# Latent attention: transposed scores in three fp32r products, with the output projection joined to it

## The edit

Scores are made transposed, with keys on partitions, so that their exponential is already what the values product takes; the transposes fall away. Queries and keys are split into a high and a low fp32r part, and three products are added up in PSUM. The negated row maximum enters as one more row of the contraction (row 96 of the queries, ones in the keys), and the causal mask as a product of an identity with a mask tile. The row maxima come from a first pass of the high parts alone, with queries on partitions, which runs up to two heads ahead; VectorE reduces it. A head has ten groups of at most 512 score columns. The values get a 65th column of ones, so that their product also holds the denominators; these go through DRAM to be inverted on 128 partitions and broadcast, and GpSimd scales the head's result and multiplies it into the gate. The output projection moves into the same stage: its first weights and most rows are split while the attention still runs, and its first 256 columns are summed row tile by row tile of the contraction. Helpers for loading and splitting weights, the set-up of constants and the moved buffers are left out below; `latent_queries` writes the values with a stride of 65.

```diff
+def out_bank(ps, u):
+    if u < NT:
+        return ps[:, 4 + u // 2, (u % 2) * OUT_N:(u % 2 + 1) * OUT_N]
+    return ps[:, u % 8, 0:OUT_N]
+def multiply_out(pe, ps, O):
+    def product(u, k):
+        t, w = u % NT, O["w"][(u // NT) % 2]
+        cols = slice(t * P, (t + 1) * P)
+        return multiply_split(pe, out_bank(ps, u), (O["high"][k][:, cols], O["low"][:, k, cols]), (w[:, 0, k, :], w[:, 1, k, :]), k == 0 and (u >= NT or u % 2 == 0), k == KT - 1 and (u >= NT or u % 2 == 1))
+    pe.wait_ge(O["w_split"], 2)
+    for k in range(KT):
+        pe.wait_ge(O["m_split"], k + 1)
+        for u in range(NT):
+            mm = product(u, k)
+            if k == KT - 1 and u % 2:
+                mm.then_inc(O["done"], 2)
+    for u in range(NT, OUT_CHUNKS * NT):
+        if u % NT == 0:
+            pe.wait_ge(O["w_split"], 2 * (u // NT) + 2)
+        if u >= 2 * NT:
+            pe.wait_ge(O["added"], u - 7)
+        elif u >= NT + 4:
+            pe.wait_ge(O["added"], 2 * (u - NT - 4) + 2)
+        for k in range(KT):
+            mm = product(u, k)
+        mm.then_inc(O["done"], 1)
...
-def latent_attention(nc, K, C, oT):
...
+def latent_attention(nc, K, C, oT, oT_at, den_dram, w_out, x_dram):
...
+    RING, SUMS, LAG = 3, 4, 2
+    E = C_QK + 1
...
+        plan = [[(0, 1, HALF)], [(0, 0, HALF)], [(1, 1, HALF)], [(1, 0, 3 * P)], [(2, 1, HALF)], [(2, 0, 2 * P), (3, 0, 2 * P)], [(3, 1, HALF)],
+                [(4, 1, HALF)], [(5, 1, 3 * P)], [(6, 1, 2 * P), (7, 1, 2 * P)]]
+        NGH = len(plan)
+        NG = NGH * C_HEADS
+        last_of = [NGH * h + NGH - 1 for h in range(C_HEADS)]
+        items = [(h, what) for h in range(C_HEADS) for what in ("k0", "k1", 0, 1, 2, 3, 4, 5, 6, 7, "row")]
+        PER_HEAD = len(items) // C_HEADS
+        def number(h, what):
+            return items.index((h, what))
+        step_items = [[] for g in range(NG + 1)]
+        for h, first, pace in [(1, 0, 2), (2, 5, 2)] + [(h, NGH * (h - 2), 1) for h in range(3, C_HEADS)]:
+            step_items[first] += [number(h, "k0"), number(h, "k1")]
+            for i in range(NT):
+                step_items[first + (1 + i // 2 if pace == 2 else 2 + i)].append(number(h, i))
+            step_items[first + (5 if pace == 2 else NGH)].append(number(h, "row"))
+        for g in range(NG):
+            step_items[g].sort()
+        row_step = {n: g for g in range(NG) for n in step_items[g] if items[n][1] == "row"}
+        COPY_LAG, INVERT_LAG, SCALE_LAG = 3, 6, 8
+        copy_at = {last_of[h] + COPY_LAG: h for h in range(C_HEADS)}
+        invert_at = {last_of[h] + INVERT_LAG: h for h in range(C_HEADS)}
+        scale_at = {last_of[h] + SCALE_LAG: h for h in range(C_HEADS)}
+        END = NG + SCALE_LAG
+        FREE = NGH * 10 + 2
+        out_loads_at = {FREE + 3 * p: p for p in range(4)}
+        out_weights_at = {FREE + 4 + 3 * p: p for p in range(4)}
+        KEYS_END = NGH * (C_HEADS - 2) + 3
+        out_rows_at = {FREE + 16: 0, KEYS_END: 1, KEYS_END + 1: 2, KEYS_END + 3: 3, KEYS_END + 5: 4, KEYS_END + 7: 5, last_of[13] + SCALE_LAG + 4: 6}
...
+        def bank_of(what):
+            return ps[:, 6:8, :].rearrange("p a n -> p (a n)") if isinstance(what, int) and what >= 4 else ps[:, 7 if what in ("k1", 1, 3) else 6, :]
+        def slot_free(n):
+            what = items[n][1]
+            return n - 1 if what in ("k1", 1, 2, 3) else n
+        def ring_free(engine, h):
+            if h >= RING:
+                engine.wait_ge(s_made, NGH * (h - RING + 1))
+        def pieces(units):
+            out, off = [], 0
+            for b, half, n in units:
+                out.append((b, half, (half + 1) * HALF - n, n, off))
+                off += n
+            return out, off
...
+                    if g - COPY_LAG in last_of:
+                        H = last_of.index(g - COPY_LAG)
+                        b = C_V if H % 2 == 0 else 0
+                        sp.wait_ge(copied_out, H + 1)
+                        sp.dma_start(den_dram[0, H:H + 1, :], cp[b:b + 1, H % 2, :]).then_inc(den_out, 16)
+                    if g - COPY_LAG - 1 in last_of:
+                        H = last_of.index(g - COPY_LAG - 1)
+                        sp.wait_ge(den_out, 16 * (H + 1))
+                        sp.dma_start(rt[:, H % 2, :], den_dram[0, H, :].rearrange("(p j) -> p j", p=P)).then_inc(den_in, 16)
+                    if g - INVERT_LAG in last_of:
+                        H = last_of.index(g - INVERT_LAG)
+                        sp.wait_ge(inverted, H + 1)
+                        sp.dma_start(den_dram[1, H, :].rearrange("(p j) -> p j", p=P), rt[:, H % 2, :]).then_inc(inv_out, 16)
+                    if g - INVERT_LAG - 1 in last_of:
+                        H = last_of.index(g - INVERT_LAG - 1)
+                        a = (H % 2) * C_V
+                        sp.wait_ge(inv_out, 16 * (H + 1))
+                        if H >= 2:
+                            sp.wait_ge(scaled, H - 1)
+                        sp.dma_start(rc[a:a + C_V, :], den_dram[1, H, :].partition_broadcast(C_V)).then_inc(inv_in, 16)
+                sp.wait_ge(v_made, NG)
+                for t in range(NT):
+                    sp.dma_start(K["X"][:, t, :], x_dram[t * P:(t + 1) * P, :]).then_inc(O["x_loaded"], 16)
+                for p in range(4, 2 * OUT_CHUNKS):
+                    load_out_weights(sp, O, w_out, p)
+                sp.wait_ge(O["x_loaded"], 16 * NT)
...
+                        pool.wait_ge(inv_in, 16 * (H + 1))
+                        pool.tensor_tensor(cp[rows, H % 2, :], cp[rows, H % 2, :], rc[rows, :], ALU.mult).then_inc(scaled, 1)
+                        pool.wait_ge(scaled, H + 1)
+                        pool.tensor_tensor(oT[rows, H // 2, :], oT[rows, H // 2, :], cp[rows, H % 2, :], ALU.mult).then_inc(pooled, 1)
...
             @block.tensor
             def _(pe):
+                def item(n):
+                    h, what = items[n]
+                    if slot_free(n) > 0:
+                        pe.wait_ge(taken, slot_free(n))
+                    if what in ("k0", "k1"):
+                        half = int(what[1])
+                        pe.matmul(bank_of(what)[0:C_NOPE, :], C["wkv"][:, h * (C_NOPE + C_V):h * (C_NOPE + C_V) + C_NOPE],
+                                  C["ckvT"][:, half * HALF:(half + 1) * HALF], start=True, stop=True).then_inc(made, 1)
+                    elif what == "row":
+                        pe.wait_ge(mx_ready, h + 1)
+                        pe.transpose(ps[0:NT, 6, 0:P], mxf[:, h % 2, :], ident[:, :]).then_inc(made, 1)
+                    else:
+                        if what == 0:
+                            pe.wait_ge(rope_high, RING)
+                            pe.wait_ge(k_high, 2 * h + 2)
+                            pe.wait_ge(q_high, h + 1)
+                        w = (what + 1) * P
+                        for c in range(0, w, HALF):
+                            c1 = min(w, c + HALF)
+                            mm = pe.matmul(bank_of(what)[:, c:c1], qh[0:C_QK, h % RING, what * P:w], kh[0:C_QK, h % RING, c:c1], start=True, stop=True)
+                        mm.then_inc(made, 1)
+                def scores(g):
+                    h, r = g // NGH, g // NGH % RING
+                    if g % NGH == 0:
+                        pe.wait_ge(row_loaded[r], 16 * (h // RING + 1))
+                        pe.wait_ge(q_split, h + 1)
+                        pe.wait_ge(rope_ready, 2 * RING)
+                    if g == 0:
+                        pe.wait_ge(mask_made, 4)
+                    if g >= 2:
+                        pe.wait_ge(e_done, g - 1)
+                    for b, half, q0, n, off in pieces(plan[g % NGH])[0]:
+                        keys, cols, out = slice(b * P, (b + 1) * P), slice(q0, q0 + n), ps[:, 4 + g % 2, off:off + n]
+                        if b // 4 == half:
+                            seen = 0 if q0 < b * P else P
+                            pe.matmul(ps[:, 4 + g % 2, off:off + 2 * P], identity[:, :], mask[:, seen:seen + 2 * P], start=True, stop=False, skip_group_check=True)
+                        pe.matmul(out, kh[0:E, r, keys], qh[0:E, r, cols], start=b // 4 != half, stop=False, skip_group_check=True)
+                        pe.matmul(out, kh[0:C_QK, r, keys], ql[0:C_QK, h, cols], start=False, stop=False, skip_group_check=True)
+                        mm = pe.matmul(out, kl[0:C_QK, r, keys], qh[0:C_QK, r, cols], start=False, stop=True, skip_group_check=True)
                     mm.then_inc(s_made, 1)
                 def values(g):
+                    h, j = g // NGH, g % NGH
+                    acc = 2 * (h % 2)
+                    if g == 0:
+                        pe.wait_ge(ones_set, 1)
+                    if j == 0 and h >= 2:
+                        pe.wait_ge(copied_out, h - 1)
+                    pe.wait_ge(e_done, g + 1)
+                    for b, half, q0, n, off in pieces(plan[j])[0]:
+                        v = C["v"][:, b, h, :]
```

(210 more changed lines are left out.)

95 lines of the change are left out of this document (47 added, 48 removed).

## The program it belongs to

```python
def mla_layer(h, positions, w_in, q_norm, w_qb, kv_norm, w_kvb, w_out):
    c_q, c_kv, k_pe, z = jnp.split(h @ w_in, splits, axis=-1)
    q = (rmsnorm_2(c_q, q_norm) @ w_qb).reshape(b, s, C_HEADS, C_NOPE + C_ROPE)      # 64 + 32
    kv = (rmsnorm_2(c_kv, kv_norm) @ w_kvb).reshape(b, s, C_HEADS, C_NOPE + C_V)     # 64 + 64
    k_nope, v = kv[..., :C_NOPE], kv[..., C_NOPE:]
    ...
    sc = (jnp.einsum('bqhd,bkhd->bhqk', qn, k_nope)
          + jnp.einsum('bqhr,bkr->bhqk', qp, k_pe)).astype(jnp.float32) * scale
    sc = jnp.where(kpos[None, :] <= qpos[:, None], sc, -jnp.inf)
    p = jax.nn.softmax(sc, axis=-1).astype(v.dtype)
    o = jnp.einsum('bhqk,bkhd->bqhd', p, v)
    ...
    return (o * jax.nn.silu(z)) @ w_out          # then x = x + y, and a last rmsnorm
```

## The kernel as it stood

| what | value |
|---|---|
| median of 3 runs | 3333.22 us |
| lowest and highest | 3331.93 and 3335.66 us |
| profiled execution, its own time | 3333.38 us |
| span of the profile | 3331.3 us |
| TensorE (PE) busy | 2819.9 us, 85% |
| VectorE (DVE) busy | 1257.6 us, 38% |
| ScalarE (ACT) busy | 1040.4 us, 31% |
| GpSimd (POOL) busy | 311.1 us, 9% |

### Profiler output for the unedited kernel

The page is one execution under the profiler, slowest core; times in us unless marked ns, Lnnn a source line. Parts: engine busy times, 40 slices in busy tenths (PEclk is TensorE's granted clock), DMA queues, the critical chain, the costliest instruction groups (busy, mean ns, idle before and its releaser), DMA issues. The chain is left out here.

```text
span 3331.3 us, 41012 instructions
## 1 busy us (share of the span) xinstructions
PE 2819.9 (85%) x15530; PEld 2256.9 (68%) x15530; DVE 1257.6 (38%) x2714; ACT 1040.4 (31%) x1665; POOL 311.1 (9%) x381
## 2 busy tenths in 40 slices
PE   5999799987399999999289996788679788888877
PEld 3887566687399999999268874678578544444457
DVE  4453421132233333333521415563230235555542
ACT  4223211012033333333322512223231234444431
POOL 0000300000200000000211702332100000000000
PEclk9999899997599999999699998889789798999988
DMA  3110551031299999998443917565312100000021
GB/s 87 38 51 7 202 208 39 13 102 60 72 356 342 344 347 345 345 344 328 164 129 99 287 50 178 134 141 116 108 28 75 53 1 1 1 0 1 1 95 63
DMA packets 295342, 445.67 MB, mean 134 GB/s; under 512 B 76140, under 2 KB 169964, under 8 KB 295085
## 3 DMA queue, kind: packets, MB, share of 16 engines
q1 hardware_dynamic: 250400, 311.16, 29.2%
q0 software_dynamic: 28768, 98.59, 9.0%
q10 hardware_dynamic: 16044, 34.17, 2.7%
HBM read 351.66 MB, written 92.05 MB: 133 GB/s over the span
## 5 line engine op out<-in xcount | busy, mean ns | idle before, releaser
L1280 PE MATMUL ps<-moe_xT,moe_wg 128*128 128x128 f32 x2048 | 251.3, 276 | 1.0 <-DVE moe_xT L1328 1.0
L1280 PE MATMUL ps<-moe_xT,moe_wu 128*128 128x128 f32 x2048 | 249.8, 275 | 0.0
L1280 PEld LDWEIGHTS ps<-moe_xT,moe_wg 128*128 128x128 f32 x2048 | 242.9, 193 | 4.0 <-issue 1.4
L1280 PEld LDWEIGHTS ps<-moe_xT,moe_wu 128*128 128x128 f32 x2048 | 239.3, 192 | 0.0
L155 DVE TENSOR_TENSOR moe_wd_parts<-moe_wd,moe_wd_parts 128x1024 fp32r<-128x1024 f32 x128 | 148.5, 1221 | 115.4 <-ACT moe_wd_parts L1309 115.4
L2539 PE MATMUL ps<-c_kT,c_q 96*128 96x512 f32 (+3 forms) x384 | 152.8, 508 | 1.2 <-ACT c_kT L2586 0.7
L2560 PE MATMUL ps<-lattn_pT,X 128*64 128x512 f32 (+3 forms) x384 | 141.6, 521 | 0.7 <-ACT lattn_pT L2613 0.7
L2613 ACT ACTIVATE lattn_pT<-ps 128x512 f32<-128x512 f32 (+1 forms) x192 | 87.8, 489 | 161.7 <-PE ps L2548 161.5
L148 PE MATMUL ps<-ab_h,abp_w 128*128 128x512 f32 x336 | 135.1, 402 | 3.5 <-DVE abp_w L155 3.5
L149 PE MATMUL ps<-ab_h,abp_w 128*128 128x512 f32 x336 | 134.4, 400 | 0.0
L150 PE MATMUL ps<-ab_h,abp_w 128*128 128x512 f32 x336 | 134.4, 400 | 0.0
(11 more groups left out here) (478 smaller groups left out, 6525.3 us busy)
## 6 DMA issues: line engine op xcount, KB each, us to landing
moe_wg<-in_w_e_gate_dram SPq DMA_DIRECT2D x128, 512.0 KB, 4.7
moe_wu<-in_w_e_up_dram SPq DMA_DIRECT2D x128, 512.0 KB, 4.7
moe_wd<-in_w_e_down_dram SPq DMA_DIRECT2D x128, 512.0 KB, 9.1
y_rows<-merge_zero POOLq DMA_DIRECT2D x49, 512.0 KB
y_rows<-moe_y ACTq DMA_DIRECT2D x32, 512.0 KB, 5.4
qk_parts<-abp_high POOLq DMA_DIRECT2D x58, 256.0 KB, 12.1
qk_parts<-abp_full POOLq DMA_DIRECT2D x58, 256.0 KB, 12.3
abp_raw<-in_ab_w_in_dram SPq DMA_DIRECT2D x22, 512.0 KB, 5.0
```

What stands on the lines that cost most here:

```text
L1280: mm = pe.matmul(ps[:, which, f * P:(f + 1) * P], w[:, k, f * P:(f + 1) * P], xT[:, k, :], start=(k == 0 and f == 0), stop=(k == KT - 1), ...
```

## On the chip

The edit saved 1.5% of the run time.

The changed kernel took 3280.6 us (median of four, 3276.09 to 3283.28) against 3332.57 us before; the ratio is 0.9846, with an interval of 0.9826 to 0.9866. It is faster by 52 us, about half of the forecast 100 us, and 5.6 us above the upper end of the range (3195 to 3275 us).

The account below looks back on a forecast made before the run. TensorE was taken to bound the attention: 328 us of work plus 16 and 20 make about 364 us instead of 450, 86 less; another 14 us from the join gave 3233 us, range 3195 to 3275.

Parts of the forecast that it names:

- The rates of TensorE's work: Attention, per head: three fp32r products 6.8 us, masks 1.0, first pass 2.1 to 2.5, values 8.0, keys 2.1; some 20.5 us.
- The stalls: Changed attention: 20 us added for TensorE's stalls on the maxima's two banks and the denominators' round trip through DRAM.
- below TensorE: Changed attention: VectorE needs about 12 us a head and ScalarE about 9, both less than TensorE's some 20.5 us.
- The first head's maxima: Start of the changed attention: 16 us added for the first head's serial maxima before any score.
- The old stage: Latent attention before the change: taken as 450 us, against about 364 us after it.
- The join: From attention to projection: weights and rows already split, so TensorE's standstill (about 3203 to 3217 us) and slow restart save 14 us.
- The way on which it might have ended slower: Score groups: ordered waits hold each of 160 to 3 us instead of 2.1, about 480 us of attention, 3365 in all; slower 0.05.

## Afterwards

### Why the direction was right and the size wrong

**The main cause of the measured outcome.** TensorE sets the time of the attention before and after, and the change takes work from it: the stretch from the first key product to the end of the value products fell from 443.9 to 397.3 us, and the way from there to the end of the projection from 109.6 to 99.3 us. That is the gain. It is about half of the forecast mainly because 31 to 34 us were lost again to one small instruction. VectorE's joining of two SBUF tiles of 128x8 maxima, on which TensorE waits, ran into GpSimd's products of two SBUF tiles, which the change introduced; it took up to 2.0 us instead of 0.17, TensorE waited 19.0 us for it in 11 waits among the score groups, and after ten of these its next key products took 2.48 to 3.43 us instead of 1.93, at a clock that fell to half (0.50 where it was read step by step). With GpSimd's products moved to another time the kernel took 3249.56 us, with the joining made as a reduction of one tile 3246.52 us, against 3280.6 us as it is. Both lie inside the forecast range.

The Trainium skill has the rule on the page "SBUF — State Buffer", section "Who interferes with whom": VectorE shares a pair of SBUF ports with GpSimd, and a VectorE instruction with two SBUF inputs contends with a GpSimd instruction that reads SBUF; whoever comes first holds the pair for the whole instruction, and on this chip a tensor_reduce never contends. The traces agree: the joining ended 0.03 us after GpSimd's product (2981.88 and 2981.85 us), and the reduction in its place took 0.17 us beside a running one.

Point by point, by the profiled execution, which came out 47 us above the forecast 3233 us (the prediction summed TensorE's work in the 160 score groups, added stalls and the first head's start, and set the sum against the old stage):

1. *The rates of TensorE's work.* Right. Three fp32r products, masks and values were put at 15.8 us a head (6.8, 1.0 and 8.0); a stretch from head 14 on with one head's worth of them, and no first pass beside them, took 15.40 us at a clock of 1.00. All the work was put at 328 us; with GpSimd's products moved, TensorE was busy 322.6 us in the 160 groups, and they took 338.3 us, waits included.
2. *The stalls: 20 us, put on the maxima's two banks and the denominators' round trip.* This step failed. Among the groups the banks cost 10.9 us (5.1 behind the reductions, 5.8 behind the negated row, which lies in one of them), and TensorE waited for no denominator. The largest wait was one that the prediction did not have, for the joining of the maxima, and its price was not its length: 19.0 us of waits less made the groups 33.5 us shorter, and 16.6 us of waits that an extra reduction added made them 26.8 us longer. The groups took 371.8 us against 348 forecast, 24 us of the miss of 47.
3. *VectorE is "below TensorE", 12 us of 20 a head.* True as an average and no help. The joining is a fraction of VectorE's time, but TensorE's next instruction in order waits for it. GpSimd, which has only two products a head, does not appear in the prediction at all.
4. *The first head's maxima, 16 us.* Too small: 25.5 us from the first key product to the first score product, of which 6.7 us are a wait for VectorE, which splits the rotary keys of all three buffers first. This is 9.5 us of the miss, read from the trace and not tried by a run.
5. *The old stage, booked at 450 us.* It took 443.9 us by the timeline; no row gives the 450. That is 6 us of the miss.
6. *The join, 14 us for the old gap and the slow restart.* The gap of 15.5 us did go, but TensorE waits 4.0 us inside the joined projection for a sum, and the way from the values to the end of the projection got 10.3 us shorter (109.6 to 99.3). This is 4 us of the miss. Taken alone the join is worth more: with the projection apart the kernel took 3303.89 us, 23 us more, since the changed attention ends with a round trip through DRAM that only the joined projection hides.

The rest, about 4 us, is that the stage began 3.9 us later in this execution (2761.86 against 2757.98 us); among the runs with the same code ahead of the stage it began anywhere from 2750.8 to 2766.0 us, so this term is chance. Without the contention the kernels still came out 13.5 and 16.6 us above the forecast: their groups beat the 348 us by 8 and 10 us (340.3 and 338.3), and the other terms outweigh that. The way on which it might have ended slower, 3 us a group, did not come: 371.8 us over 160 groups are 2.3 us each.

### What to carry to other kernels

When a change gives work to an idle GpSimd, list the VectorE instructions with two SBUF inputs that may meet it in time, and among them those on which TensorE waits in order: move one of the two, or give the VectorE instruction one input or a PSUM operand. A wait of one or two microseconds on a busy TensorE, repeated every head, can cost more than its length: here 1.8 and 1.6 times that in the groups of two pairs of profiled executions, and 1.6 and 1.2 times by the medians of the same pairs. Before crediting a join of two stages, look at what the new first stage ends with.

### What the runs showed of the hardware

VectorE's maximum of two 128x8 SBUF tiles took 0.17 us alone. When it started inside a GpSimd product of two SBUF tiles of 64x1024 (2.35 us), it ended 0.02 or 0.03 us after that product, in 11 cases of 11 that TensorE waited for; a reduction of the same data as one tile took 0.17 us in 13 cases of 13 inside such a product. In the other order GpSimd is held: its product took 3.20 us when a VectorE splitting of two SBUF tiles was still running.

A wait of 1.50 us in an otherwise full queue of TensorE was followed by a granted clock of 0.50 about two microseconds later, and four products took 2.87 instead of 1.93 us. Not every wait does it: in the changed kernel one of 1.51 us was followed by the usual 1.93 us, and in the run with the added reduction one of 1.26 us was followed by the same products in 1.93 us and the next, of 1.27 us, by 3.31 us. Summed over the heads the price was 33.5 us for 19.0 us of waits in one pair of profiled executions, and 26.8 for 16.6 in another.
